# A transformer block with forgetting attention: four transfers in flight to the end, own tokens loaded by half, gate2 units moved forward

## The diff under test

`window` returns 4 for every transfer. Of the own tokens only the first half of the columns is loaded; the other half is made by VectorE with two bitwise exclusive ors: once of the two halves of the own block in `x_tok`, before that block is normalised in place, and later of that mix with the loaded half. The load of c goes from SyncE's queue to ScalarE's. ScalarE's wait for the small loads, with the rounding of `wf_raw`, goes from before the first KV unit to behind KV unit 3, and VectorE's part of it to scale1 unit 14. The four late gate2 units stand behind FF2 2, 6, 10 and 14, and what is made of them comes earlier too. The last sum is made and stored in two halves, the second through ScalarE's queue. The bytes of one load fall from 1,024 KB to 512 KB.

```diff
@@ -17,6 +17,7 @@
 P = 128
 F32 = mybir.dt.float32
 F32R = mybir.dt.float32r
+I32 = mybir.dt.int32
 BF16 = mybir.dt.bfloat16
 ALU = mybir.AluOpType
 ACT = mybir.ActivationFunctionType
@@ -35,7 +36,7 @@
 FFK = DFF // P
 HALF = D // 2
 RING = 8
-GATES_BEHIND = (16, 19, 22, 24)
+GATES_BEHIND = (2, 6, 10, 14)
 HALVES = 4
 
 
@@ -161,12 +162,15 @@
     return 2 * (W_OF[name, u] + 1)
 
 
+Y_PARTS = (((0, N),), ((0, N // 2), (N // 2, N)))
+
+
 FINE = tuple(range(2 * FFK // KU - 7, 2 * FFK // KU))
 
 
 def window(p):
 
-    return 4 if p < len(PLAN) - 12 else 3
+    return 4
 
 
 def occupant(p, hf):
@@ -260,6 +264,7 @@
         c_row = sb("c_row", [P, D])
 
         c_one, = over(("c_one", [1, D], F32))
+        _, x_mixed = over(("under_mixed", [P, D - HALF], F32), ("x_mixed", [P, HALF], I32))
         span, = over(("span", [P, S], F32))
         vg, vn, zt = over(("vg", [P, N], F32), ("vn", [P, N], F32), ("zt", [P, 2, N], F32))
         gate1_row = sb("gate1_row", [P, D])
@@ -347,6 +352,8 @@
         bs_loaded = sem("bs_loaded")
         ws_masked = sem("ws_masked")
         x_own_loaded = sem("x_own_loaded")
+        x_halves_mixed = sem("x_halves_mixed")
+        x_other_made = sem("x_other_made")
         gate_added = sem("gate_added")
         diag_ready = sem("diag_ready")
         vg_gelu = sem("vg_gelu")
@@ -399,7 +406,6 @@
         @block.sync
         def _(sp):
 
-            sp.dma_start(c_one[:, :], c_in).then_inc(c_loaded, 16)
             for b in range(NB):
                 sp.dma_start(x_tok[:, b, :], x_in[b]).then_inc(x_loaded[b], 16)
             for p, unit in enumerate(PLAN):
@@ -436,9 +442,10 @@
                     sp.dma_start(span[0:H, :], span_in[0:H, :]).then_inc(small_loaded, 16)
                     sp.dma_start(span[64:65, :], span_in[H:H + 1, :]).then_inc(small_loaded, 16)
             for n in range(2):
+                first, end = Y_PARTS[n][0]
                 sp.wait_ge(y_ready, n + 1)
-                sp.dma_start(out[:, N * n:N * (n + 1)], y[:, n, :]).then_inc(y_stored, 16)
-            sp.wait_ge(y_stored, 32)
+                sp.dma_start(out[:, N * n + first:N * n + end], y[:, n, first:end]).then_inc(y_stored, 16)
+            sp.wait_ge(y_stored, 48)
 
 
         @block.gpsimd
@@ -695,6 +702,7 @@
                     act.activation(xhat[:, b, KU * j:KU * (j + 1), :],
                                    bank[4 * (b % 2) + j][:, :].rearrange("p (k n) -> p k n", n=P), ACT.Copy).then_inc(x_out, 1)
 
+            act.dma_start(c_one[:, :], c_in).then_inc(c_loaded, 16)
             act.wait_ge(consts_made, CONSTS)
             for j in range(4):
                 act.wait_ge(c_spread, j + 1)
@@ -703,9 +711,6 @@
                 x_stats(b)
             for b in range(NB):
                 x_copies(b)
-            act.wait_ge(small_loaded, 64)
-            act.activation(wf[:, :, 0:H], wf_raw[:, :, :], ACT.Copy).then_inc(wf_rounded, 1)
-
             for s, unit in enumerate(PLAN):
                 if unit[0] != "w":
                     continue
@@ -716,6 +721,9 @@
                     round_chunks(s, u)
                 else:
                     round_unit(s, name, u)
+                if (name, u) == ("KV", 3):
+                    act.wait_ge(small_loaded, 64)
+                    act.activation(wf[:, :, 0:H], wf_raw[:, :, :], ACT.Copy).then_inc(wf_rounded, 1)
                 if (name, u) == ("Q0", 1):
                     values_out(0)
                     keys_out(0, (0, 1))
@@ -767,7 +775,7 @@
 
                     act.dma_start(ws[:, :, :], w_s_t).then_inc(ws_loaded, 16)
                     act.dma_start(bs[0:1, :], b_s.unsqueeze(0)).then_inc(bs_loaded, 16)
-                    act.dma_start(x1[:, :], x_own).then_inc(x_own_loaded, 16)
+                    act.dma_start(x1[:, 0:HALF], x_own[:, 0:HALF]).then_inc(x_own_loaded, 16)
                     prob_t_copy(5)
                 if (name, u) == ("VG0", 2):
                     exp_of(6)
@@ -828,8 +836,12 @@
                     ff_highs(DFF // N - 1)
                 if (name, u) == ("FF2", 9):
                     gate_copy(4)
-                if (name, u) == ("FF2", 27):
+                if (name, u) == ("FF2", 19):
                     gate_copy(5)
+
+            first, end = Y_PARTS[1][1]
+            act.wait_ge(y_ready, 3)
+            act.dma_start(out[:, N + first:N + end], y[:, 1, first:end]).then_inc(y_stored, 16)
 
 
         @block.vector
@@ -857,6 +869,20 @@
                 at = ADA[m] + t
                 dve.scalar_tensor_tensor(out=w, in0=w, scalar=1.0, in1=c_row[:, :], op0=ALU.mult, op1=ALU.mult,
                                          accum_out=ada_sum[:, at:at + 1]).then_inc(ada_summed, 1)
+
+            def mix_halves():
+
+                dve.wait_ge(x_loaded[NB - 1], 16)
+                dve.wait_ge(c_spread, 4)
+                dve.tensor_tensor(x_mixed[:, :], x_tok[:, NB - 1, 0:HALF].bitcast(I32), x_tok[:, NB - 1, HALF:D].bitcast(I32),
+                                  ALU.bitwise_xor).then_inc(x_halves_mixed, 1)
+
+            def other_half():
+
+                dve.wait_ge(x_own_loaded, 16)
+                dve.wait_ge(x_halves_mixed, 1)
+                dve.tensor_tensor(x1[:, HALF:D].bitcast(I32), x_mixed[:, :], x1[:, 0:HALF].bitcast(I32),
+                                  ALU.bitwise_xor).then_inc(x_other_made, 1)
 
             def x_norm(b):
                 dve.wait_ge(x_rooted, b + 1)
@@ -1013,6 +1039,7 @@
                 dve.wait_ge(half_used, halves_done("OUT", 2 * KQ + 2 * n + 1))
                 dve.wait_ge(gate_ready, n + 1)
                 dve.wait_ge(x_own_loaded, 16)
+                dve.wait_ge(x_other_made, 1)
                 dve.tensor_tensor(x1_hat[:, at], bank[n][:, :], gate1_row[:, at], ALU.mult).then_inc(mix_scaled, 1)
                 dve.wait_ge(mix_scaled, n + 1)
                 dve.tensor_tensor(x1[:, at], x1_hat[:, at], x1[:, at], ALU.add).then_inc(x1_ready, 1)
@@ -1043,11 +1070,15 @@
                 dve.wait_ge(gate_ready, 4 + n + 1)
                 dve.tensor_tensor(y[:, n, :], bank[n][:, :], gate2_row[:, at], ALU.mult).then_inc(y_scaled, 1)
                 dve.wait_ge(y_scaled, n + 1)
-                dve.tensor_tensor(y[:, n, :], y[:, n, :], x1[:, at], ALU.add).then_inc(y_ready, 1)
+                for first, end in Y_PARTS[n]:
+                    dve.tensor_tensor(y[:, n, first:end], y[:, n, first:end], x1[:, N * n + first:N * n + end],
+                                      ALU.add).then_inc(y_ready, 1)
 
             dve.wait_ge(consts_made, CONSTS)
             dve.tensor_copy(sel[:, :, :], neg_sel[:, :].unsqueeze(2).to_broadcast([P, H, P])).then_inc(sel_ready, 1)
             for b in range(NB):
+                if b == NB - 1:
+                    mix_halves()
                 x_norm(b)
             dve.wait_ge(c_ready, 4)
 
@@ -1069,13 +1100,15 @@
                     ada_unit(s, m, t)
                     if m == "scale1" and t % 2 == 1:
                         mod_group(t // 2)
-                    if (m, t) == ("scale1", KU):
+                    if (m, t) == ("scale1", KC - 2):
                         dve.tensor_scalar(gq_scaled[:, :], vecs[:, V_GQ:V_GQ + 1], float(P) ** -0.5, None,
                                           ALU.mult).then_inc(gq_ready, 1)
                         dve.wait_ge(wf_rounded, 1)
                         dve.tensor_tensor(wf[:, :, 32:32 + H], wf_raw[:, :, :], wf[:, :, 0:H].bitcast(F32),
                                           ALU.subtract).then_inc(wf_ready, 1)
                 at = (name, u, after)
+                if at == ("VG1", 3, 0):
+                    other_half()
                 if at == ("Q0", 3, 1):
                     qk_scale("K0")
                 if at == ("Q1", 1, 1):
@@ -1157,7 +1190,7 @@
                     ff_low(DFF // N - 2)
                 if at == ("FF2", 4, 0):
                     gate_diag(1)
-                if at == ("FF2", 25, 0):
+                if at == ("FF2", 15, 0):
                     gate_diag(2)
                 if at == ("FF2", 5, 0):
                     ff_low(DFF // N - 1)
@@ -1526,7 +1559,7 @@
                     turn_ff(DFF // N - 1)
                 if (name, u) == ("FF2", 7):
                     gate_sum(4)
-                if (name, u) == ("FF2", 26):
+                if (name, u) == ("FF2", 17):
                     gate_sum(5)
```

## What the kernel has to compute

```python
mod = silu(c) @ w_ada + b_ada
shift1, scale1, gate1, shift2, scale2, gate2 = split(mod, 6)
h = modulate(rms_norm(x, g_mix), shift1, scale1)
q, k, v, f_logit, u_g, v_g = split(h @ w_in)
attn = forgetting_attention(rms_norm(q, g_q), rms_norm(k, g_k), v, f_logit + b_f)   # causal
sgu  = gelu(u_g) * (tril(w_s) @ layer_norm(gelu(v_g)) + b_s)                       # by chunks of 128
x = x + gate1 * (concat([attn, sgu]) @ w_out)
h2 = modulate(rms_norm(x, g_ffn), shift2, scale2)
x = x + gate2 * (square(relu(h2 @ w_ff1)) @ w_ff2)
```

## The kernel as it stood

| what | value |
|---|---|
| median of 3 runs | 780.83 us |
| profiled execution, its own time | 784.13 us |
| its span (slowest core) | 782.2 us |
| spans of the 8 cores | 776.3 to 782.2 us |
| TensorE, VectorE, ScalarE busy | 678.5, 637.8, 439.2 us |
| moved by DMA | 258.63 MB, mean 331 GB/s |
| share of DMA in the chain of waits | 83% |
| mean granted TensorE clock, two dies | 0.918 and 0.949 of full |

### Profiler output for the unedited kernel

How to read it: one execution, slowest core, us unless ns; L and a number is a source line. 1 busy time by engine, 2 the same in 40 slices (tenths; PEclk the granted TensorE clock), 3 DMA queues, 4 the chain that set the end, 5 groups by cost and what they waited for, 6 DMA issues and landing times.

```text
span 782.2 us, 7953 instructions; the slowest of 8 cores (776.3 to 782.2 us)
## 1 busy us (share of the span) xinstructions
PE 678.5 (87%) x2808; PEld 527.3 (67%) x2808; DVE 637.8 (82%) x667; ACT 439.2 (56%) x615; POOL 34.2 (4%) x35
## 2 busy tenths in 40 slices
PE   4329998889699899878889968999999999997887
PEld 2318876666576687655767756887777777775666
DVE  1749979868989987866998798988788888887786
ACT  5524224246822353166767758876776767765545
POOL 1000000000000000010000000110101111000000
PEclk9758887778789999999999998999999999999799
DMA  8999999999999999999999999999999999999995
GB/s 251 342 324 321 334 344 339 340 336 336 345 341 341 333 340 333 348 334 342 339 340 339 339 333 337 341 338 338 333 345 340 340 332 342 339 343 328 300 320 196
DMA packets 36221, 258.63 MB, mean 331 GB/s; under 512 B 4043, under 2 KB 4299, under 8 KB 4949
## 3 DMA queue, kind: packets, MB, share of 16 engines
q1 hardware_dynamic: 35892, 256.55, 97.1%
q10 hardware_dynamic: 290, 1.58, 0.6%
HBM read 257.59 MB, written 0.52 MB: 330 GB/s over the span
## 4 chain that ended last, share of the span: by engine, by line
DMA 83%; DVE 8%; ACT 3%; PE 3%; SPq 1%; issue 1%; ACTq 0%
DMA raw<-in_stream 81%; DVE raw L858 5%; DVE w_lo L843 2%; DMA span<-in_span 2%; ACT w_hi L491 1%; ACT xhat L512 1%; PE bank L1205 1%; PE bank L1206 1%; PE bank L1198 1%; ACT h_hi L516 0%; SPq L404 0%; DVE k_nat L949 0%; ACT sq L533 0%; SPq L428 0%; ACT L732 0%
## 5 line engine op out<-in xcount | busy, mean ns | idle before, releaser
L843 DVE TENSOR_TENSOR w_lo<-raw,w_hi 128x1024 fp32r<-128x1024 f32 x290 | 348.6, 1244 | 80.7 <-ACT w_hi L491 77.5
L491 ACT ACTIVATE w_hi<-raw 128x1024 fp32r<-128x1024 f32 x290 | 293.8, 1053 | 166.5 <-DMA raw<-in_stream 141.7
L1175 PE MATMUL bank<-w_hi,h_hi 128*128 128x512 f32 x608 | 259.1, 426 | 73.6 <-DVE w_lo L843 63.2
L1177 PE MATMUL bank<-w_lo,h_hi 128*128 128x512 f32 x608 | 250.9, 413 | 0.0
L1176 PE MATMUL bank<-w_hi,h_lo 128*128 128x512 f32 x608 | 250.9, 413 | 0.0
L858 DVE SCALAR_TENSOR_TENSOR raw<-raw,c_row 128x2048 f32<-128x2048 f32 x88 | 199.6, 2286 | 14.2 <-DMA raw<-in_stream 13.7
L1175 PEld LDWEIGHTS bank<-w_hi,h_hi 128*128 128x128 f32 x608 | 122.9, 202 | 118.3 <-DVE w_lo L843 70.6
L1177 PEld LDWEIGHTS bank<-w_lo,h_hi 128*128 128x128 f32 x608 | 123.0, 202 | 27.3
L1176 PEld LDWEIGHTS bank<-w_hi,h_lo 128*128 128x128 f32 x608 | 123.2, 203 | 23.6
L1175 PE MATMUL bank<-w_hi,ff_hi 128*128 128x512 f32 x100 | 42.5, 425 | 8.1 <-DVE w_lo L843 7.9
L512 ACT ACTIVATE xhat<-xhat,mod,a 128x512 f32<-128x512 f32 x16 | 12.2, 808 | 65.9 <-DVE a L877 65.9
(11 more groups left out here) (162 smaller groups left out, 527.8 us busy)
## 6 DMA issues: line engine op xcount, KB each, us to landing
raw<-in_stream SPq DMA_DIRECT2D x239, 1024.0 KB, 12.4
x_tok<-in_x SPq DMA_DIRECT2D x4, 1024.0 KB, 11.7
x<-in_x_own ACTq DMA_DIRECT2D x1, 1024.0 KB, 16.1
raw<-in_stream SPq DMA_DIRECT2D x2, 512.0 KB, 7.5
ws<-in_w_s_t ACTq DMA_DIRECT2D x1, 512.0 KB, 10.4
out<-y SPq DMA_DIRECT2D x2, 256.0 KB, 4.9
vecs<-in_vecs SPq DMA_DIRECT2D x1, 65.0 KB, 20.1
wf_raw<-in_w_f SPq DMA_DIRECT2D x1, 64.0 KB
```

The lines of the kernel that those rows point to most:

```text
L491: act.activation(w_hi[:, half % HALVES, :, :], raw[:, SLOT[s][hf], part:part + 2, :], ACT.Copy).then_inc(w_rounded, 1)
L843: dve.tensor_tensor(w_lo[:, SLOT[s][hf], part:part + 2, :], raw[:, SLOT[s][hf], part:part + 2, :], w_hi[:, half % HALVES, :, :].bitcast(F3 ...
L1175: pe.matmul(dst, lhsT=hi, rhs=wh, start=start, stop=False)
L1177: return pe.matmul(dst, lhsT=hi, rhs=wl, start=False, stop=stop)
```

## Forecast, written ahead of the run

The stream of transfers was taken to set the time, with the DMA engines busy nearly throughout; 1.5 + 0.4 + 1.0 + 2.5 + 0.2 - 1.2 = 4.4 us off 780.8 us gave 776.4 us, range 772.8 to 779.8 us.

## Timing with the edit

Change in run time: -0.36%.

The kernel after takes 778.02 us (median of 13 runs), the one before 780.83 us (median of 13). The ratio is 0.9964, with a 95% interval of 0.9952 to 0.9977: 2.8 us faster, where 4.4 us were forecast.

What follows compares the result with a forecast made beforehand.

Steps and rivals of the forecast that it cites:

- half the bytes of own tokens: Own-token load: half of the 1,024 KB goes, 0.52 MB at 339 GB/s, 1.5 us saved; the replacing VectorE copy fits in slack.
- earlier start: Start of the stream: the first token load starts about 0.4 us earlier, since c moves to another queue.
- wait at the front: First key and value units: slices at 324 and 321 GB/s lose 1.9 us; moving ScalarE's wait behind unit 3 returns 1 us.
- tail: From 730 us: a 1.9 us hole, then 300 GB/s; without gate units there and with four in flight, 2.5 us back.
- split store: End of the kernel: splitting the last sum and store returns 0.2 us.
- four in flight: Behind the last landing: landings bunch, one more unit is queued for TensorE, charged at 1.2 us.
- The way to the other side: Last four units: TensorE underfed, clock falls, 9 us more against 5.6 us saved, ending near 784 us; slower, chance 0.08.

## Review

### Why the prediction came near, and what it had wrong

**The sign and the range held; the two largest terms did not, and the total came near in part by luck.** Forecast were 776.4 us within 772.8 to 779.8 us, measured were 778.02 us. The sum was 1.5 us (half the bytes of own tokens) + 0.4 (earlier start) + 1.0 (wait at the front) + 2.5 (tail) + 0.2 (split store) - 1.2 (four in flight) = 4.4 us. Bytes, tail and store were priced at 3.0 us and are worth 0.7, the front was priced at 1.4 and is worth 2.1; the second error hides part of the first.

**The main cause of the gain is the wait that left the front.** It is the largest part that was measured by itself, 1.3 of the 2.8 us. ScalarE used to wait for four small loads before it touched the first key and value unit. They landed at 47.9 us, and the unit could have been worked from 34 us. VectorE works the units in the order of the list and stood idle behind that unit for 13.0 us, so the slots of the next `ada` units stayed full and SyncE stood before a full ring: 27.0 us of waits on such slots from 34 to 100 us, 14.2 us once the wait is moved. The stream lost 0.65 to 0.87 MB by 100 us and did not win it back. With ScalarE's wait and the load of c put back, and the rest of the change in place, the kernel took 779.72 us, ratio 0.9991 (0.9979 to 1.0004): 0.7 us are left of the gain. With the wait moved alone in the kernel before, it gained 1.3 us, ratio 0.9983 (0.9972 to 0.9994).

**Front, forecast 1.0 + 0.4 us: right in mechanism, under-priced.** The two moves, of the wait and of c, were priced together at 1.4 us. Undoing both cost 2.1 us (0.9991 less 0.9964, times 780 us), the wait alone gave 1.3 us. The rows showed 1.9 us of lost rate in two slices, at 324 and 321 GB/s; about half of it was written off as if it would be caught up. The kernel with the wait alone moved had 0.77 MB more by 100 us than the one before, 2.3 us at 339 GB/s, and gained 1.3 us; undoing both moves took 0.75 MB, 2.2 us, and cost 2.1 us. For the move of c the mean rate of the first 20 us tells: 271 to 275 GB/s in the five kernels with it, 264 to 268 in the three without, 0.14 MB, 0.4 us as forecast. The move of c was not run alone, and the intervals are too wide to add 1.3 and 0.4 to 2.1 us exactly.

**Bytes, forecast 1.5 us: failed.** The step was "0.52 MB at 339 GB/s". With the whole load and no exclusive ors the ratio was the same, 0.9964. Reading 4 KB out of every 8 KB brought the rate of all transfers down to 307 GB/s in the mean of the cores from 340 to 360 us, with a DMA share of 0.99 on the slowest core, and to 310 to 313 in the three other kernels that read so; the whole load left it at 340, and the same half from an array without gaps at 337. What the spared bytes gave, the gaps took: by 400 us the kernel after has moved 134.39 MB and the one with the whole load 134.89 (means of the cores), 0.50 MB less for a load that is 0.52 MB smaller, so its weights were no further. The Trainium skill, page "DMA: Bandwidth & Descriptors", section "Latency and other measured facts", tells of a fall of rate in copies within HBM where the rows lie large powers of two apart, and advises padded rows or contiguous tiles. The runs here agree with the second advice (337 against 307 GB/s); its figures are for distances of 512 KiB and more, which no run here has. Why the gaps cost so much stays open: in the kernel after the load lands at 349.6 us on the slowest core, and the mean rate of the cores is still 293 GB/s from 350 to 355 us and 318 from 355 to 360. Open is also whether the array without gaps turns the rate into time (ratio 0.9957, interval 0.9944 to 0.9971).

**Tail, forecast 2.5 - 1.2 us: failed in the first, too small in the second.** The 2.5 us were for a hole in the transfers at 730 us and a low rate behind it, the 1.2 us for a longer queue of work behind the last landing. With the four gate units put back behind FF2 16, 19, 22 and 24 the kernel took 777.91 us (ratio 0.9967), 0.2 us more; with three in flight at the end 776.97 us (0.9958), 0.5 us less; neither is clear of 0.9964. Everything but the moves at the front, bytes and tail and store together, is worth 0.7 us, where the sum had 3.0. The hole itself was read rightly: it is there in all three kernels with three in flight at the end, at 325, 334 and 329 GB/s in the mean of the cores from 700 to 755 us, and in none of the five with four, at 338 to 340. It goes with the window, not with the gate units, and what failed is its price: lost rate was taken for lost time.

The kernel with three in flight and all else of the change lost 0.51 MB there, 1.5 us of stream, and was no slower. For the end hangs on TensorE: in the kernel after, the chain of waits leaves the stream at 747.3 us, and TensorE works without a break from 749.6 to 771.7 us, 22 us for the last eight units. A transfer that lands earlier there only lengthens the queue in front of it. That queue was forecast to grow by 1.2 us; from the end of the stream to the last product's use it grew from some 6.1 us (772.2 to 778.3) to 7.8 us (763.9 to 771.7), on the slowest cores, and with three in flight alone put back it was 5.0 us (766.7 to 771.7). In the profiled execution before, whose own time was 3.3 us above the median, TensorE also came out of a break at the lower clock: on the slowest core its products took 0.43 us each until 759.9 us and 0.23 us from there. What such a break costs the median no run tells.

**Split store, forecast 0.2 us:** from the first operation of the last sum to the end of the span it is 3.9 us before and 3.7 us after, one execution each, as forecast. The split was not run alone.

**The way to the other side did not come about.** Half speed at the end was feared because TensorE would be fed slower than it works; its price, 9 us, is near what the rows give, 48 products of four units at 0.43 instead of 0.23 us, 9.6 us. From 730 us the granted clock is 1.00 (2.4 GHz) in every window shown of the kernel after.

**What stays open:** the gate units and three in flight were not put back together, so a loss that needs both is not excluded. The run with the wait and c put back bounds it, for a kernel with the late front: all the rest of the change together is worth 0.7 us there, by its interval 1.6 us at most. For the early front the bound is wider: between the wait moved alone (0.9983) and the whole change (0.9964) lie 1.5 us, known to about 1.4 us, of which the move of c is some 0.4.

### What to carry to other kernels

Where the transfers set the time from end to end, look first for the earliest wait that lets the ring run full: a loss of rate at the front is paid in large part (1.3 of 2.3 us and 2.1 of 2.2 us here), while one close to the end can vanish in the queue of the engine that finishes last. Loading half as many bytes isn't half the cost when the half is cut out of longer rows; lay it out without gaps and compare the rate. And before a hole near the end is priced, look at what works behind it: here one of 1.5 us came and went with no change of the time that could be measured.

### What the runs showed of the hardware

- A load of 128 rows of 4 KB on ScalarE's queue, beside the stream of 1 MB transfers on SyncE's, lands in 14.2 to 15.2 us on the slowest cores when it skips 4 KB after each row (four kernels) and in 13.8 us when it does not (one kernel); twice the bytes without gaps land in 15.1 to 16.1 us (three kernels). The mean rate of the 8 cores from 340 to 360 us is 307 to 313, 337, and 337 to 340 GB/s.
- The last of the small loads (2 KB) was issued at 34.1 us and landed 13.8 us later, behind the transfers in flight on the same queue, which take 12.4 us themselves.
- Going from four 1 MB transfers in flight to three for the last 12 leaves a hole: 285 instead of 338 GB/s from 720 to 730 us on the slowest core, with a DMA share of 0.78 instead of 1.00, and 297 instead of 338 GB/s in the mean of the cores.
- TensorE's granted clock was 0.50 (1.2 GHz) from 40 to 60 us in the kernel before, where it had been idle from 34 to 48 us and was busy 6 us behind that, and 0.84 in the kernel after, where it was busy 12.5 of the 20 us. The clock is not what slowed the stream: the kernel with ScalarE's wait and the load of c put back has 1.00 from 60 to 80 us and 320 GB/s on its slowest core, the one after 0.86 and 341.
